# Holding back the opening weight slots behind the first x tile, and evicting modulation pieces where they are multiplied

**Profiler page.** How to read it: one execution, slowest core, us unless ns; L and a number is a source line. 1 busy time by engine, 2 the same in 40 slices (tenths; PEclk the granted TensorE clock), 3 DMA queues, 4 the chain that set the end, 5 groups by cost and what they waited for, 6 DMA issues and landing times.

```text
span 1540.4 us, 26482 instructions; the slowest of 8 cores (1534.2 to 1540.4 us)
## 1 busy us (share of the span) xinstructions
PE 1431.2 (93%) x9294; PEld 748.5 (49%) x9294; DVE 1035.8 (67%) x1067; ACT 796.6 (52%) x970; POOL 325.3 (21%) x773
## 2 busy tenths in 40 slices
PE   2668978999999999999999999999999999999996
PEld 1334533445555544454456566544554544444444
DVE  1556546658579776858855534666767977867886
ACT  3345144457456555736555525546737663765452
POOL 2112111223222222222212102012212221212210
PEclk9989989999999999999999999999999999999998
DMA  9968546555657845455644822655544544445623
GB/s 211 206 131 137 88 68 110 98 91 98 118 87 116 146 74 89 83 90 96 109 74 70 145 49 40 104 82 86 88 69 82 86 73 80 82 69 121 138 44 110
DMA packets 62246, 151.67 MB, mean 98 GB/s; under 512 B 12962, under 2 KB 27938, under 8 KB 61604
## 3 DMA queue, kind: packets, MB, share of 16 engines
q0 software_dynamic: 33984, 120.34, 48.7%
q1 hardware_dynamic: 28132, 29.64, 6.2%
HBM read 252.42 MB, written 17.85 MB: 175 GB/s over the span
## 4 chain that ended last, share of the span: by engine, by line
PE 80%; DVE 7%; ACT 5%; issue 4%; DMA 3%; POOL 0%; DVEq 0%; SPq 0%; ACTq 0%; POOLq 0%
PE pp L382 73%; PE pS L382 5%; DVE Y L404 2%; DMA xa<-xp 2%; PE pN L382 2%; ACT ha L401 2%; ACT Y L401 2%; ACT E L401 1%; DVE Y L408 1%; DVE R L408 1%; DVE bg L404 1%; DMA R<-stp 1%; ACT hb L401 1%; DVE ha L404 1%; DVE xb L404 1%
## 5 line engine op out<-in xcount | busy, mean ns | idle before, releaser
L404 DVE SCALAR_TENSOR_TENSOR Y<-E,par_t,Y 128x1184 f32<-128x1184 f32 (+1 forms) x368 | 502.5, 1367 | 256.0 <-ACT Y L401 226.2
L382 PE MATMUL pp<-ha,wsl 128*128 128x512 bf16 (+1 forms) x1840 | 423.8, 381 | 2.2 <-DVE xa L404 0.8
L382 PE MATMUL pp<-R,wsl 128*128 128x512 bf16 (+2 forms) x1928 | 421.0, 375 | 1.4 <-ACT rstd L401 1.0
L382 PE MATMUL pp<-hb,wsl 128*128 128x512 bf16 x1792 | 403.5, 384 | 6.2 <-DVE xb L404 5.6
L401 ACT ACTIVATE E<-pp 128x1024 f32<-128x1024 f32 x192 | 196.4, 1024 | 329.2 <-PE pp L382 319.8
L382 PEld LDWEIGHTS pp<-R,wsl 128*128 128x128 bf16 x1928 | 185.3, 98 | 213.4 <-issue 2.3
L382 PEld LDWEIGHTS pp<-hb,wsl 128*128 128x128 bf16 x1792 | 175.5, 99 | 219.2 <-issue 18.6
L401 ACT ACTIVATE Y<-E,par_t 128x1184 f32<-128x1184 f32 (+1 forms) x184 | 240.6, 1307 | 65.8 <-DVE E L408 21.1
L382 PEld LDWEIGHTS pp<-ha,wsl 128*128 128x128 bf16 x1840 | 175.7, 99 | 192.4 <-issue 10.8
L411 POOL COPY cffn<-E 128x2 f32<-128x2 f32 x176 | 78.7, 447 | 442.0 <-ACT E L401 442.0
L408 DVE TENSOR_TENSOR R<-Y 128x1184 bf16<-128x1184 f32 (+1 forms) x86 | 112.2, 1304 | 5.2 <-ACT Y L401 5.1
(11 more groups left out here) (110 smaller groups left out, 984.9 us busy)
## 6 DMA issues: line engine op xcount, KB each, us to landing
wsl<-ffn_up POOLq DMA_DIRECT2D x88, 512.0 KB, 5.4
wsl<-w_ada POOLq DMA_DIRECT2D x48, 512.0 KB, 8.3
wsl<-ffn_down POOLq DMA_DIRECT2D x32, 448.0 KB, 5.1
wsl<-w_in POOLq DMA_DIRECT2D x16, 512.0 KB, 10.1
wsl<-w_out POOLq DMA_DIRECT2D x16, 512.0 KB, 7.4
wsl<-ffn_down POOLq DMA_DIRECT2D x16, 512.0 KB, 5.4
wsl<-w_uv POOLq DMA_DIRECT2D x16, 512.0 KB, 6.7
o_ffn_s<-E SPq DMA_DIRECT2D x88, 80.0 KB, 4.7
```

What stands on the lines that cost most here:

```text
L382: add("pe", lambda e, l=l, r=r, i=i: e.matmul(out_ap, lhsT=l, rhs=r, start=(start and i == 0), stop=(stop and i == n - 1)), reads=rk, writ ...
L404: add("dve", lambda e: e.scalar_tensor_tensor(out=out, in0=in0, scalar=scalar, in1=in1, op0=op0, op1=op1), reads=reads, writes=writes)
```

**Old kernel.**

- time, median of 3 (range): 1544.66 us (1543.51 to 1544.83)
- profiled execution, its own time: 1542.21 us
- its span, slowest core: 1540.4 us
- spans of the eight cores: 1534.2 to 1540.4 us
- TensorE busy: 1431.2 us (93%)
- VectorE busy: 1035.8 us (67%)
- ScalarE busy: 796.6 us (52%)
- GpSimd busy: 325.3 us (21%)
- mean granted TensorE clock by core: 0.982 to 0.984
- moved by the core's DMA engines: 151.67 MB, 98 GB/s in the mean

**Task.**

```python
def rmsnorm(x, g):
    return x * rsqrt(mean(x * x, axis=-1) + EPS) * g

def trunk(x, c, ...):                                   # D_MODEL 1024, two layers
    for l in range(2):
        mod = silu(c) @ w_ada[l] + b_ada[l]             # 6 x 1024 per sequence
        sh1, sc1, g1, sh2, sc2, g2 = split(mod, 6)
        h = rmsnorm(x, norm_mix[l]) * (1 + sc1) + sh1
        if l == 0:                                      # pooling groups | short gated conv
            a, xin, bg, cg = split(h @ w_in0, ...)
            mix = concat(pool_mixer(a, state), bg * causal_dwconv(cg * xin, ...)) @ w_out0
        else:                                           # spatial gating MLP
            ...
        x = x + g1 * mix
        h = rmsnorm(x, norm_ffn[l]) * (1 + sc2) + sh2
        up = causal_dwconv(h @ ffn_up[l], ...)
        ga, va = split(up, 2)
        x = x + g2 * ((gelu(ga) * va) @ ffn_down[l])
    return rmsnorm(x, norm_final), ...
```

**Modification.** The DMAs of the first six modulation pieces read the key of the first x tile, so they are issued after it has landed; the second x tile is requested ahead of the sample tokens, and the first filling of the slots moves behind GpSimd's small setup work. In the background, the product of a modulation piece and its eviction are now one step instead of two. The two empty steps between the column sums and the root are gone. The side work of the first mixer stage starts at 0.5 of the stage instead of 0.25. In the opening the products of x with the reciprocal root of the second tile are emitted by pairs between the affine steps, and those of the sample tokens after them. At the end the last 128 tokens are multiplied by the final norm's weight on ScalarE before their root is known, and by the root in two VectorE operations of 128x512.

```diff
@@ WStream._issue @@
+            rd = [("x", 0, 0, 0)] if kind == "ada" and spec[1] == 0 and spec[2] < 6 else []
...
             add("pool", lambda e, s=s, src=src, n=n: e.dma_start(out=wsl[s][:, 0:n], in_=src),
-                writes=[("w", s)], dma=True)
+                reads=rd, writes=[("w", s)], dma=True)
@@ pump @@
         f = (BG["c"] / c - BG["s0"]) / (0.97 - BG["s0"])
-        for _ in range(2 if BG["sdone"] + 3 < m * f else 1):
-            if BG["sdone"] < m * f and not (BG["lock"] and BG["sdone"] % 2 == 0):
-                bg_sub("side", "sdone")
+        if BG["sdone"] < m * f and not BG["lock"]:
+            bg_sub("side", "sdone")
@@ g_stats @@
             sums(st, ti)
+        rstd_pow(0, 9 if st.samp else 8)
         yield
-        yield
-        rstd_pow(0, 9 if st.samp else 8)
         yield
@@ ffn, last stage @@
         seg_sums(2)
+        for k in range(8):
+            act(bgs_v[:, k, :], xseg(st, k, 896, 128), AF.Copy, xK(st, k, 1) + ["par"], [("bg", k // 4)],
+                scale=par(P_NFIN + k))
         fin_pop(8)
         seg_bcast(2)
         o, ks = stage_slot(2)
         o3 = o.rearrange("p (k n) -> p k n", n=128)
+        rs_ap, rkeys = fq[0][3], fq[0][4]
         for hh in range(2):
-            for k, c0, n, rs_ap, rkeys in fq[hh * 4:hh * 4 + 4]:
-                stt(o3[:, k, :], xseg(st, k, c0, n), par(P_NFIN + k), rs_ap, ALU.mult, ALU.mult,
-                    xK(st, k, 1) + rkeys + ["par"], [ks[hh]] + (ks[2:] if hh == 0 else []))
-            store(yp_d[:, hh * 4:hh * 4 + 4, 1920:2048], o3[:, hh * 4:hh * 4 + 4, :], [ks[hh]])
+            kk = slice(hh * 4, hh * 4 + 4)
+            tt(o3[:, kk, :], bgs_v[:, kk, :], rs_ap.unsqueeze(1).to_broadcast([128, 4, 128]), ALU.mult,
+               [("bg", hh)] + rkeys, [ks[hh]] + (ks[2:] if hh == 0 else []))
+            store(yp_d[:, kk, 1920:2048], o3[:, kk, :], [ks[hh]])
@@ setup @@
         load_x(A_, 0)
+        load_x(A_, 1)
         load(xs_t[:, :, :], xs_d[:, :, :], [("x", 0, k, 2) for k in range(8)])
-        load_x(A_, 1)
-        W.tick()
...
         for t in range(15):
             pset(rc_t[:, t:t + 1], 1.0 / (t + 1), [("rc", t)])
+        W.tick()
@@ program @@
-        def scale_x(ti):
+        def scale_x(ti, ks=range(8)):
             off = ti * 512
-            for k in range(8):
+            for k in ks:
                 tt(xr[:, ti, k, :], xseg(A_, k, off, 512), rst(ti), ALU.mult, xK(A_, k, ti) + [("rstd", ti)], xrK(k, ti))
...
-        scale_x(1)
-        tt(bgs_v, xs_t[:, :, :], rst(2).unsqueeze(1).to_broadcast([128, 8, 128]), ALU.mult,
-           [("x", 0, k, 2) for k in range(8)] + [("rstd", 2)], bgk01)
+        scale_x(1, (0, 1))
         adas(3, 4)
         open_get()
         for q in range(4):
+            ks = (2 * q, 2 * q + 1)
             adas(4 + q, 5 + q)
             for ti in range(2):
-                for k in (2 * q, 2 * q + 1):
+                for k in ks:
                     affine(ti, k, "act" if k % 2 == 0 else "dve")
+                if ti == 0 and q < 3:
+                    scale_x(1, (2 * q + 2, 2 * q + 3))
             if q >= 1:
                 open_k(A_, (2 * q - 2, 2 * q - 1))
+        tt(bgs_v, xs_t[:, :, :], rst(2).unsqueeze(1).to_broadcast([128, 8, 128]), ALU.mult,
+           [("x", 0, k, 2) for k in range(8)] + [("rstd", 2)], bgk01)
...
-        bg_stage("m0A", [g_idle(16)] + norm_gens(B_, 0), ada_gens(0, 8, 18), True, 0.25)
+        bg_stage("m0A", [g_idle(16)] + norm_gens(B_, 0), ada_gens(0, 8, 18), True, 0.5)
```

**Effect.** New time over old: 0.9886, so faster.

The changed kernel takes 1526.55 us in the median of 4 runs (1525.48 to 1530.43) against 1544.66 us (median of 3) for the kernel before. The ratio of the two is 0.9886, with a 95% interval of 0.9859 to 0.9913, so it is faster by 17.6 us (0.0114 x 1544.66). The forecast was 1525.5 us in a range of 1515 to 1537 us.

A forecast was written before the change was run, and what follows sets the result against it. The prediction took TensorE to bound the kernel except in its first 300 us, where the change mostly acts. Its terms 5 + 6 + 7 + 1.3, about 19 us, led from 1544.7 to 1525.5 us, range 1515 to 1537 us.

The forecast's parts named there:

- The opening, counted at 5 us: First 100 us: holding weight slots back and root products by pairs bring the pooling state's request forward; 5 us counted.
- The first mixer stage, counted at 6 us: TensorE's 15.8 us eviction wait goes by evicting at once and starting side work at half the stage; 6 us counted.
- the way to a slower kernel: Opening: weight slots started about 9 us later arrive last at every step; kernel near 1547 us; chance of slower 0.04.
- The second mixer stage, counted at 7 us: TensorE's 11.8 us wait for a modulation piece's eviction goes by evicting it at once; 7 us counted.
- The end, counted at 1.3 us: Last 128 tokens: two wide products replace eight of the fourteen that take 6.46 us, saving 1.3 us; the stores follow.

**Why the prediction was right, and where its terms were wrong.**

The main cause of the measured 17.6 us is the eviction of a modulation piece (a product of 0.6 us into a shared bank) in the same step as its product; it works in the second mixer stage. Before, the eviction stood one turn later in VectorE's order, behind a pooling chain. In the second mixer stage a piece multiplied at 204.63 us was evicted at 218.25, and TensorE waited 6.48 us for the bank in front of the next norm's column sums. With this part alone put into the old kernel the time fell from 1544.2 to 1533.9 us (ratio 0.9930, interval 0.9913 to 0.9947), 10.8 us by the ratio. With this part alone taken out of the new kernel the gain was gone (0.9988, interval 0.9961 to 1.0016). The Trainium skill, page "TensorE: Matmul & The Clock Gate", section "Architectural detail: the array is 16× 32×32, not 1× 128×128", says that the queues of ScalarE and VectorE are strict FIFO; the trace agrees, as the eviction of 0.19 us starts at 218.25, just as the chain in front of it ends, which had begun a last run of four operations at 213.10.

- **The direction and the total were right.** The forecast was 1525.5 us and the kernel took 1526.55. The sum of the four terms was 19 us, the measured gain 17.6. But of the terms, 5, 6, 7 and 1.3 us, the traces' medians over the cores give 4.1, -4.4, 16.2 and 1.5, and 1.5 us were lost in the last stage, which had no term. So the agreement of the total is luck: the gain of the second mixer stage, more than twice its term, paid for a first stage that lost instead of gaining. The direction is not luck: the term counted highest was the wait whose removal turned out to be the main cause.
- **The opening, counted at 5 us, brought 4.1, and for one of the two reasons given.** The prediction expected the second x tile 4 to 5 us earlier because the weight slots no longer share the transfers with it. The first tile landed 3.7 us earlier, not some 6, and the second over 11 us earlier, at about 20.4 us instead of 32. Yet the second tile's squares start at 31.93 us instead of 32.05: the first modulation piece now comes at 24.89 instead of 15.28, the first tile's sums and root wait behind it, and ScalarE is not free for the second tile before 31.93. The prediction let the later piece take back the first tile's gain only; it took the second's too. With the old order of the loads put back the kernel took the same time (ratio 0.9889 to the kernel before, against 0.9886). The Trainium skill, page "DMA: Bandwidth & Descriptors", section "SWDGE vs HWDGE vs iDMA", says that each DMA engine takes turns between the queues of both kinds. The trace agrees that the weight slots took from the x tile, whose squares start at 13.82 instead of 17.54 without them, and it shows that this was not worth anything. The 4.1 us are the root products by pairs (with those of the sample tokens behind them): with the old order of these products alone the request of the pooling state went from 53.1 back to 57.0 us, and the first residual of stream A came 4.2 us later.
- **The first mixer stage, counted at 6 us, brought nothing: it gave back the opening's gain as well.** The prediction took the one-step eviction and the later start of the side work, at half of the stage, together as the cure. The wait for the eviction did fall from 15.8 to 3.1 us, and the norm of stream B began 10.1 us earlier. But the later start did that and not the one step: with the one step alone in the old kernel 12.7 us of the wait stayed, with the later start and evictions in two steps only 4.6 us did. The one step could not remove it: with evictions in one step and the side work from a quarter of the stage, a product at 91.50 us met a pooling chain of VectorE, and the eviction, which stands behind that chain in the order of the program, started at 99.83. And with the later start the ten modulation pieces were then all loaded after 112 us. Up to there the DMA engines had fallen to a share of 0.28; from there to 152 us they stood at 0.94, TensorE worked 29.62 of 40 us instead of 34.99, and its granted clock was 0.87 where it had been 1.00. The first residual of stream A came at 169.4 us, before at 169.1. With the start alone put back to a quarter of the stage the wait for the eviction was 13.9 us again, yet that residual came at 163.5 us and the kernel took 1519.2 us (ratio 0.9851, interval 0.9829 to 0.9874, which just overlaps that of the whole change, 0.9859 to 0.9913). Some of the 5.9 us is the chip's; against an otherwise equal kernel on the same chip, save for the order of the opening loads, it is 3.4 us, and those two kernels' times do not overlap (1518.5 to 1520.6 against 1523.9 to 1527.6 us). In the prediction, slots that come late were only the way to a slower kernel, through the opening's gate; they were real, but their cause was the later start of the side work.
- **The second mixer stage, counted at 7 us, brought 16.2.** This is the term that was mis-sized. The wait for the eviction there fell from 11.8 to 3.3 us, so the 8.5 us of waits were read correctly; the one step alone shortened the stage by just 8.5 us (121.9 to 113.4 us). The other 7.7 us the prediction did not price at all. A part is the root at once after the column sums. In the old kernel it was computed 8.7 us after the sums had ended (229.49 against 220.8), in the new one 4.5 us (219.63 against 215.16), and TensorE had waited 2.2 us for it. With the root two steps late again the stage took 110.7 us instead of 105.7, and the kernel 1535.1 us (ratio 0.9955, interval 0.9938 to 0.9971). That run undoes more than the root: its broadcast of the root came seven steps after the sums, against six in the old kernel and five in the new one. So 5.0 of the 7.7 us are an upper estimate for the early root together with the shorter way to its broadcast, and the early root was not tried alone. The rest, 2.7 us (113.4 to 110.7), lies between kernels that differ in all the other parts and was not separated. The parts also depend on each other: with the one step alone in the old kernel TensorE's wait for the root grew from 2.2 to 4.3 us, and with everything but the one step the stage took 118.0 us, only 3.9 less than before. The stage's granted clock is in it too, 0.87 and 0.87 in the two stretches of 20 us from 200 us before, 1.00 and 0.84 after; how many us that is was not separated.
- **The end, counted at 1.3 us, brought 1.5** by the traces (11.1 to 9.6 us from the last residual to the end). Six products and two wide ones take 4.52 us of VectorE's time where fourteen took 6.46. This was not tried by itself.

The kernel with the late root and the longer norm lost 10.7 us by the ratios, more than the 5.0 us of the second mixer stage's median core. Its slowest core was 4.7 us later than the new kernel's at the first residual of stream B, with 4.1 to 5.6 us of waits for modulation weights on the four cores that ended last, and 2.2 us came in the last stage in the median of the cores. These four cores were behind the other four already at the first residual of stream A (169.5 to 173.3 against 165.4 to 166.1 us); why was not tried.

**What to carry to other kernels.**

An eviction of 0.19 us can cost the matrix engine 6 us when it is queued one turn after its product, behind a long chain of an in-order engine. Put it where the product is, above all when the bank it empties is shared. Then look at what the evicting engine still has in its queue when the product ends: in the second mixer stage the move cut the wait from 11.8 to 3.3 us, in the first, where the chain was already queued, only from 15.8 to 12.7. And a wait that goes is not yet time: with 13.9 us of it and loads spread over the stage the kernel was faster than with 3.1 us of it and the loads crowded. Read the gain of a change at a milestone behind the next stage, not where the wait vanished: here 10 us were won by the middle of a stage and lost by its end, as the weight loads had been moved into its second half. Loads on a fixed number of slots should be spread over the time in which the transfer engines are idle, so a later start of side work is a later start of its loads.

**What the runs showed of the hardware that was not expected.**

- A cast load of 512 KB that is issued at 14.34 us, while the second x tile and the sample tokens are still on their way, is ready only at 24.89 us, 10.6 us later; the median of the modulation weight loads over that kernel is 9.1 us. In the old kernel the same load was issued at 1.55 us and was ready at 15.28, 13.7 us later. So the start 12.8 us later took only 3.1 us off its way, with the DMA engines busy nearly all the time.
- The 2 MB load of the second x tile took 29.0 us from request to landing next to seven weight loads and behind the sample tokens, and 17.9 us when the weight loads were held back until the first tile had landed and the sample tokens came behind it.
- The granted clock of TensorE was lower where TensorE waited more. In the same stretch of 40 us (112 to 152 us) it was 1.00 with 34.99 and with 36.10 us of work and 0.87, a mean of its two levels of 1.2 and 2.4 GHz, with 29.62 us. The stretch before it (80 to 112 us) shows that the work of a stretch alone does not settle it: 0.79 with 19.28 us of work and 0.79 with 26.08.
